# Memory tokens turned before their root is known, and weight tiles loaded ahead of x and the tables

## The chip, the cores and the metric

One core of one Trainium2 chip runs the kernel. The metric is the device time of one execution in microseconds; lower is better.

## The reference, cut to what matters

The kernel computes four parallel branches and a second block with two mixers and four feed-forward layers, all for 256 tokens of width 1024. The change touches the fourth branch only, cross attention to 256 memory tokens, whose keys and values come first in the kernel. Cut to that part:

```python
def _rmsnorm(x, g):
    xf = x.astype(jnp.float32)
    y = xf * lax.rsqrt(jnp.mean(xf * xf, axis=-1, keepdims=True) + EPS)
    return (y * g.astype(jnp.float32)).astype(x.dtype)

# first block: m = _rmsnorm(mem, norm_mem); kv = m @ w_mem_kv  (keys 512 wide, values 512 wide)
# h = _rmsnorm(x, norm_pre); the queries and gates are columns of h @ w_in
# softmax(q @ k^T * XM_HD ** -0.5) @ v, for 4 heads of width 128
```

The root (the rsqrt) is one number for each memory token, and the product with the weights is linear, so it may be applied to a token's keys and values instead of to the token.

## The kernel before

The weights come as a stream of tiles of 128 x 2048 (1 MB); each is split by ScalarE and VectorE into a high and a low part in fp32r, and TensorE makes each product in three passes (high by high, high by low, low by high). Three slots hold tiles, and all the stream goes through one DMA queue in order of issue. The first four tiles are `mk0`, `mk1` (keys) and `mv0`, `mv1` (values) of the memory; the first is loaded and split in four pieces. Ahead of them the memory tokens are squared, their root is taken on GpSimd, VectorE scales them, TensorE turns them (a transpose, 128 columns at a time), and ScalarE and VectorE split what was turned, with the gain. The same is done for x ("pre") between the third and the fourth tile. Each engine runs its own list in order, and semaphores join the lists.

Of the kernel before, what the change touches and what calls it, by code (L numbers as in the profile page):

```python
# [104 lines left out]

CON = {}
_at = 0
for _n, _w in (("ident", 128), ("upto", 128), ("before", 128), ("ones", 128), ("causal", 256),
               ("window", 256), ("rowok", 2), ("rope", 256)):
    CON[_n] = _at  # L110
    _at += _w
# [46 lines left out]
def lay_out(a):  # L158
# [80 lines left out]
    for name, v in (("onorm", a["dn_norm"][0]), ("gmn", a["gm_norm"][0]), ("bs", a["spatial_b"][0].reshape(-1)),  # L239
                    ("dtb", np.tile(a["dt_bias"][0], TT)), ("alog", np.tile(a["a_log"][0], TT)),  # L240
                    ("sink", a["sinks"][0])):
        row[:, ROW[name]:ROW[name] + v.shape[0]] = v[None, :]
    con, level, hot = constants()
    tok = lambda v: v[0].reshape(TT, P, D).transpose(1, 0, 2)
    blk = lambda w: w[0].reshape(CMP_L // 2, P, P).transpose(1, 0, 2).reshape(P, TW)
    pos = lambda p: p[0].reshape(CMP_L // 2, P).T
    tbl = np.full((BUCKETS + 1, NSA_H), NEG, np.float32)
    tbl[:BUCKETS] = a["rel_bias_2"]
    arrays = {
        "stream": stream, "x": tok(a["x"]), "mem": tok(a["mem"]), "vec": vec, "row": row, "con": con,  # L250
        "level": level, "hot": hot,
        "spatial": a["spatial_w"][0].transpose(1, 0, 2), "bucket_bias": tbl,
        "post": np.broadcast_to(a["norm_post"][0], (P, D)),
# [8 lines left out]
def build(nc, A, out):  # L262
    ctx = ExitStack()
    with ctx:
        def sb(name, shape, dt=F32):
            return ctx.enter_context(nc.sbuf_tensor(name, shape, dt))
# [8 lines left out]
        xs = sb("xs", [P, TT, D])  # L275
        nt = sb("nt", [P, 2, KC, S], F32R)
        nth, ntl = nt[:, 0], nt[:, 1]
        vec = sb("vec", [P, NVEC])
        row = sb("row", [P, NROW])
        con = sb("con", [P, NCON])  # L280
        small = sb("small", [P, 1000])
        SCR = 14336
        with nc.sbuf_tensor("scr_a", [P, 2048], F32), nc.sbuf_tensor("nt_y", [P, 2, KC, S], F32R) as nt_y, \
# [92 lines left out]
        def split_high(act, t, i=None):  # L376

            act.wait_ge(raw_here[t % SLOTS], val(16 * (t // SLOTS + 1), by(i, 16)))
            if t >= SLOTS:
                act.wait_ge(w_used, val(t - SLOTS + 1, by(i, SLOTS)))  # L380
            n = TW if i is not None else USED.get(PLAN[t], TW)
            nc.scalar.activation(high[t % SLOTS][:, 0:n], raw[t % SLOTS][:, 0:n], ACT.Copy).then_inc(w_high, 1)  # L382
# [120 lines left out]
            return by_rows(name) or name == "f0"  # L503

        NORMS = ["mem", "pre", "post", "f0", "mx0", "f1", "f2", "mx1", "f3", "final"]
        SCALED = ["mem", "pre"]
        LATE = ["f0", "mx0", "f1", "f2", "mx1", "f3"]
        SPREAD = ["f0", "f1", "f2", "mx1", "f3"]
        norm_src = {"mem": scr[:, 0:TT * D].rearrange("p (t c) -> p t c", t=TT)}
        norm_ss = {n: tiny(TT) for n in NORMS}  # L510
        norm_ms = {n: tiny(TT) for n in NORMS}
# [24 lines left out]
        def pool_norm(pool, name, tiles=range(TT)):  # L536
            n = NORMS.index(name)
            for t in tiles:
                pool.wait_ge(norm_sum, TT * n + t + 1)
                nc.gpsimd.tensor_scalar(norm_ms[name][:, t:t + 1], norm_ss[name][:, t:t + 1], 1.0 / D, EPS, ALU.mult,  # L540
                                        ALU.add).then_inc(norm_mean, 1)
                pool.wait_ge(norm_mean, TT * n + t + 1)
                nc.gpsimd.tensor_tensor(norm_rs[name][:, t:t + 1], norm_ms[name][:, t:t + 1], power[:, 0:1],
                                        ALU.pow).then_inc(norm_root, 1)
# [36 lines left out]
        def late_at(name, chunk):  # L581
            return KC * LATE.index(name) + chunk + 1
# [32 lines left out]
        def pool_late_root(pool, name):  # L615

            pool_norm(pool, name)
            n = SPREAD.index(name)
            root_here(pool, name)
            if n:  # L620
                pool.wait_ge(late_spread, n)
            nc.gpsimd.tensor_scalar(half_rs[name], norm_rs[name], 0.5, 1.0, ALU.mult, ALU.mult)
            for t in range(TT):
                nc.gpsimd.tensor_scalar(diag[:, t, :], ident, norm_rs[name][:, t:t + 1], 1.0, ALU.mult, ALU.mult)\
                    .then_inc(late_diag, 1)

        def pe_late_root(pe, name):

            n = SPREAD.index(name)
            pe.wait_ge(late_diag, TT * (n + 1))  # L630
            pe.wait_ge(late_low, late_at(name, KC - 1))
            for t in range(TT):
                last = nc.tensor.matmul(ps[0][:, P * t:P * t + P], ones, diag[:, t, :], start=True, stop=True)
            last.then_inc(late_spread, 1)

        def act_late_root(act, name):
            n = SPREAD.index(name)
            act.wait_ge(late_spread, n + 1)
            nc.scalar.activation(root_row[:, :], ps[0][:, 0:S], ACT.Copy).then_inc(late_root, 1)

        def root_row_here(eng, name):
            eng.wait_ge(late_root, SPREAD.index(name) + 1)
# [128 lines left out]
        def bank_read(name, ins):  # L771
            ins.then_inc(bank_done[UNIT[name] % 2], 1)
# [814 lines left out]
        @block.sync  # L1587
        def _(sp):

            for t in range(TT):  # L1590
                sp.dma_start(norm_src["mem"][:, t, :], A["mem"][:, t, :]).then_inc(mem_here[t], 16)
            sp.dma_start(ident, A["con"][:, 0:P]).then_inc(ident_here, 16)
            sp.dma_start(vec[:], A["vec"]).then_inc(ident_here, 16)
            for b in range(4):
                c = slice(512 * b, 512 * b + 512)
                sp.dma_start(raw[0][:, c], A["stream"][0, :, c]).then_inc(raw_here[0] if b == 3 else first_here[b], 16)
            sp.dma_start(x[:, :, :], A["x"]).then_inc(x_here, 16)
            sp.dma_start(con[:, P:NCON], A["con"][:, P:NCON]).then_inc(row_here, 16)
            sp.dma_start(row[:], A["row"]).then_inc(row_here, 16)
            for t in range(1, SLOTS):  # L1600
                sp.dma_start(raw[t][:], A["stream"][t]).then_inc(raw_here[t], 16)
            with sp.Fori(1, (NT - 1) // SLOTS) as i:
                for c in range(SLOTS):
                    tile = sp.snap(i * SLOTS + c)
                    sp.wait_ge(w_low, i * SLOTS + (c - SLOTS + 1))
                    sp.dma_start(raw[c][:], A["stream"][bass.ds(tile, 1)].rearrange("o p w -> (o p) w"))\
                        .then_inc(raw_here[c], 16)
            t = NT - 1
            sp.wait_ge(w_low, t - SLOTS + 1)
            sp.dma_start(raw[t % SLOTS][:], A["stream"][t]).then_inc(raw_here[t % SLOTS], 16)  # L1610
            for q in range(PARTS):
                c = slice(512 * (q % 2), 512 * (q % 2) + 512)
                sp.wait_ge(norm_scaled, TT * len(SCALED) + q + 1)
                sp.dma_start(out[:, q // 2, c], xs[:, q // 2, c]).then_inc(out_written, 16)
            sp.wait_ge(out_written, 16 * PARTS)

        @block.gpsimd
        def _(pool):
# [2 lines left out]
            nc.gpsimd.memset(one_col, 1.0).then_inc(setup_done, 1)  # L1621
            pool.wait_ge(setup_done, 2)
            nc.gpsimd.memset(sw["k"], 0.0).then_inc(zeroed, 1)
            pool_norm(pool, "mem")
            pool_norm(pool, "pre")

            pool.wait_ge(turn_low, turn_done("ym"))
# [73 lines left out]
        def _(act):  # L1701
# [7 lines left out]
                act_late_turn(act, norm, range(4, KC))  # L1709
                act_norm(act, norm)  # L1710

            act_norm(act, "mem")
            act.wait_ge(ident_here, 32)
            for b in range(4):
                c = slice(512 * b, 512 * b + 512)
                act.wait_ge(raw_here[0] if b == 3 else first_here[b], 16)
                nc.scalar.activation(high[0][:, c], raw[0][:, c], ACT.Copy).then_inc(w_high if b == 3 else first_high, 1)
                act_turn(act, "mem", slice(b, b + 1))
            split_high(act, 1)
            for name, dst in (("mk0", xm["k"][:, 0:512]), ("mk1", xm["k"][:, 512:1024])):  # L1720
                act_step(act, name)
                bank_read(name, nc.scalar.activation(dst, read_bank(act, name)[:, :], ACT.Copy))
            act_step(act, "mv0")
            act.wait_ge(turn_low, turn_done("mem"))
            act_norm(act, "pre")
            act_step(act, "mv1")
            act_turn(act, "pre")
            for j in range(2):
# [230 lines left out]
        @block.vector  # L1959
        def _(dve):  # L1960
            ch = Chain(dve, "dve_chain")
            dve_norm(dve, "mem")
            for b in range(4):
                c = slice(512 * b, 512 * b + 512)
                if b == 3:
# [4 lines left out]
                    .then_inc(w_low if b == 3 else first_low, 1)  # L1970
                dve_turn(dve, "mem", slice(b, b + 1))
            split_low(dve, 1)
            dve.wait_ge(row_here, 32)
            nc.vector.tensor_scalar(neg_sink, rowof("sink", SW_H), -1.0, None, ALU.mult).then_inc(dn_setup, 1)
            dve_step(dve, "mk0")
            dve_step(dve, "mk1")
            dve_step(dve, "mv0")
            dve_norm(dve, "pre")
            dve_step(dve, "mv1")
            for j in range(2):  # L1980
                name = f"mv{j}"
                bank_read(name, nc.vector.tensor_copy(as3(xm["v"], TT)[:, :, CW * j:CW * j + CW],
                                                      r3(read_bank(dve, name), TT)))
                if j == 0:
                    dve_turn(dve, "pre")
            for name in ("xmq0", "xmq1", "xmz0"):
                dve_step(dve, name)

# [438 lines left out]

        @block.tensor
        def _(pe):
            pe.wait_ge(ident_here, 32)  # L2430
            pe_norm(pe, "mem")
            w, out_ = slot(0, KC, CW), ps[bank_of("mk0")]
            for k in range(KC):
                if k % 2 == 0:
# [8 lines left out]
            last.then_inc(w_used, 1)  # L2443
            pe_plain(pe, "mk1", "F", None, NTM)
            pe_plain(pe, "mv0", "T", None, NTM)
            pe_norm(pe, "pre")
            pe_plain(pe, "mv1", "T", None, NTM)
            pe_plain(pe, "xmq0", "F", "pre")
# [372 lines left out]
```

## Time and profile before

| what | value |
|---|---|
| time, median of 3 | 1461.89 us (1461.01 to 1462.62) |
| profiled execution | 1461.56 us, span 1459.8 us |
| TensorE busy | 1422.2 us, 97% of the span |
| VectorE, ScalarE, GpSimd busy | 934.8, 746.9, 72.1 us |
| chain that ended last | TensorE 79%, VectorE 3% |
| DMA | 239.73 MB, mean 164 GB/s |

The profile is of one execution. Busy times are sums over the span; a stretch in which TensorE stands still is seen only in the timeline and in the waits. In the timeline a row gives start, duration, engine, line, what is written and read, and in brackets the idle time before it with what ended it. A granted clock (PEclk) of 1.00 is TensorE's full speed.

### The profile page before, as it was taken

The page shows a single profiled execution, that of the slowest core. Times are in us where ns is not written, and L with a number is a line of the kernel's source. Part 1 is how long each engine was busy: PE and PEld are TensorE (multiplying, and loading weights), DVE is VectorE, ACT ScalarE, POOL GpSimd, SP SyncE. Part 2 cuts the span into 40 slices and gives each one's busy share as a digit, 9 for nine tenths or more (in the row PEclk, how much of TensorE's full clock was granted, in tenths as well). Part 3 has the DMA queues.
Part 4 walks back from the last instruction along what each step waited for, and adds up shares of the span by engine and source line. Part 5 has one row for each costly group of instructions (what it writes and reads, how often), then busy time and mean ns, then how long its engine had stood idle before and what let it go on. Part 6 is the DMA issues. An engine that isn't in the chain of part 4 may idle for free.

```text
span 1459.8 us, 24101 instructions
## 1 busy us (share of the span) xinstructions
PE 1422.2 (97%) x9468; PEld 1307.1 (90%) x9468; DVE 934.8 (64%) x1341; ACT 746.9 (51%) x1005; POOL 72.1 (5%) x99
## 2 busy tenths in 40 slices
PE   6999999999999999999999999999999999999997
PEld 6999998999998888898988888888889999988886
DVE  4546688665556656678766566766567478665656
ACT  5657474244446444457654444544445358554443
POOL 1000000010002000020030000200001000000000
PEclk9999999999999999999999999999999999999999
DMA  7442543045554555553365555665555400455552
GB/s 296 153 156 93 177 137 113 33 172 190 174 173 147 206 194 172 200 179 127 117 215 206 187 175 198 219 214 178 196 174 191 154 30 2 154 203 196 185 198 86
DMA packets 34779, 239.73 MB, mean 164 GB/s; under 512 B 4043, under 2 KB 4187, under 8 KB 6801
## 3 DMA queue, kind: packets, MB, share of 16 engines
q1 hardware_dynamic: 33264, 232.02, 46.1%
q0 software_dynamic: 1440, 6.67, 1.4%
q8 instruction: 53, 0.87, 0.2%
q14 instruction: 22, 0.17, 0.0%
HBM read 237.07 MB, written 1.08 MB: 163 GB/s over the span
## 4 chain that ended last, share of the span: by engine, by line
PE 79%; DVE 3%; issue 1%; ACT 1%; POOL 0%; DVEq 0%; POOLq 0%; ACTq 0%
PE ps L678 21%; PE ps L649 11%; PE ps L650 11%; PE ps L651 11%; PE ps L681 11%; PE ps L882 2%; PE ps L905 2%; PE ps L1153 1%; PE ps L892 1%; PE ps L2576 1%; PE ps L2568 1%; PE ps L591 1%; DVE low L388 1%; PE ps L2580 1%; PE ps L2750 1%
## 5 line engine op out<-in xcount | busy, mean ns | idle before, releaser
L388 DVE TENSOR_TENSOR low<-raw,high 128x2048 fp32r<-128x2048 f32 (+2 forms) x198 | 448.5, 2268 | 230.6 <-ACT high L382 228.3
L382 ACT ACTIVATE high<-raw 128x2048 fp32r<-128x2048 f32 (+2 forms) x198 | 373.6, 1888 | 58.4 <-PE ps L651 49.3
L678 PE MATMUL ps<-nt,high 128*128 128x512 f32 x1344 | 335.8, 392 | 0.0
L678 PEld LDWEIGHTS ps<-nt,high 128*128 128x128 f32 x1344 | 244.2, 189 | 46.3 <-issue 0.9
L681 PEld LDWEIGHTS ps<-nt,low 128*128 128x128 f32 x1344 | 183.3, 190 | 13.1
L681 PE MATMUL ps<-nt,low 128*128 128x256 f32 x1344 | 187.4, 282 | 0.0
L649 PE MATMUL ps<-nt,high 128*128 128x256 f32 x648 | 184.8, 285 | 1.5 <-DVE low L388 0.9
L650 PE MATMUL ps<-nt,high 128*128 128x256 f32 x648 | 183.3, 283 | 0.0
L651 PE MATMUL ps<-nt,low 128*128 128x256 f32 x648 | 183.3, 283 | 0.0
L649 PEld LDWEIGHTS ps<-nt,high 128*128 128x128 f32 x648 | 124.3, 192 | 2.0 <-DVE low L388 1.1
L649 PE MATMUL ps<-high,hth 128*128 128x512 f32 x320 | 125.0, 391 | 0.0
L650 PE MATMUL ps<-low,hth 128*128 128x512 f32 x320 | 125.0, 391 | 0.0
L651 PE MATMUL ps<-high,htl 128*128 128x512 f32 x320 | 124.5, 389 | 0.0
L650 PEld LDWEIGHTS ps<-nt,high 128*128 128x128 f32 x648 | 124.3, 192 | 0.0
L651 PEld LDWEIGHTS ps<-nt,low 128*128 128x128 f32 x648 | 124.3, 192 | 0.0
L1251 ACT ACTIVATE scr<-ps 128x512 f32<-128x512 f32 x44 | 26.3, 599 | 116.5 <-PE ps L681 114.7
L1267 ACT ACTIVATE hth<-scr 128x512 fp32r<-128x512 f32 x40 | 25.3, 632 | 118.0 <-PE ps L651 106.1
L651 PEld LDWEIGHTS ps<-high,htl 128*128 128x128 f32 x320 | 60.1, 188 | 12.8
L649 PEld LDWEIGHTS ps<-high,hth 128*128 128x128 f32 x320 | 60.2, 188 | 11.5
L650 PEld LDWEIGHTS ps<-low,hth 128*128 128x128 f32 x320 | 60.2, 188 | 11.0
L1320 DVE TENSOR_TENSOR scr<-ps,scr 128x512 f32<-128x512 f32 x44 | 30.4, 690 | 56.6 <-ACT scr L1251 56.6
L649 PE MATMUL ps<-high,nt 128*128 128x256 f32 (+2 forms) x208 | 64.0, 308 | 1.1 <-DVE low L388 1.1
(386 smaller groups left out, 2393.9 us busy)
## 6 DMA issues: line engine op xcount, KB each, us to landing
raw<-in_stream SPq DMA_DIRECT2D x216, 1024.0 KB, 5.0
late<-in_w POOLq DMA_DIRECT2D x1, 2048.0 KB, 8.9
scr<-bias_by_distance POOLq DMA_DIRECT2D x1, 2048.0 KB, 11.0
scr<-in_mem SPq DMA_DIRECT2D x2, 512.0 KB, 4.5
raw<-in_stream SPq DMA_DIRECT2D x4, 256.0 KB, 6.6
x<-in_x SPq DMA_DIRECT2D x1, 1024.0 KB, 8.9
out<-xs SPq DMA_DIRECT2D x4, 256.0 KB, 2.5
row<-in_row SPq DMA_DIRECT2D x1, 588.0 KB, 10.8
```

What stands on the lines that cost most here:

```text
L382: nc.scalar.activation(high[t % SLOTS][:, 0:n], raw[t % SLOTS][:, 0:n], ACT.Copy).then_inc(w_high, 1)
L388: nc.vector.tensor_tensor(low[t % SLOTS][:, 0:n], raw[t % SLOTS][:, 0:n], high[t % SLOTS][:, 0:n].bitcast(F32), ALU.subtract).then_inc(w_l ...
L649: nc.tensor.matmul(out_, stat[0], mov[0], start=first, stop=False, skip_group_check=True)
L650: nc.tensor.matmul(out_, stat[0], mov[1], start=False, stop=False, skip_group_check=True)
L651: return nc.tensor.matmul(out_, stat[1], mov[0], start=False, stop=last, skip_group_check=True)
L678: nc.tensor.matmul(r3(bank, 2), wt[0][:, k, col:col + P], nt[:, :, k, :], start=k == 0, stop=False, skip_group_check=True)
L681: last = nc.tensor.matmul(bank[:, S:2 * S], wt[1][:, k, col:col + P], nth[:, k, :], start=False, stop=k == KC - 1, skip_group_check=True)
L882: last = nc.tensor.matmul(ps[a % 2][:, c], u["q"][:, P * t:P * t + P], u["k"][:, 0:c.stop - c.start], start=True, stop=True)
L905: last = nc.tensor.matmul(ps[6 + a % 2][:, d * t:d * t + d], at_p[a % 2][:, c.start + P * kt:c.start + P * kt + P], u["v"][kt], start=kt = ...
L1251: nc.scalar.activation(r3(ff["sg"], 2), halves(gate_ps)[1], ACT.Copy).then_inc(ff_gcross, 1)
L1267: nc.scalar.activation(hth[:, :, :], r3(ff["h"], 2), ACT.Copy).then_inc(ff_hhigh, 1)
L1320: nc.vector.tensor_tensor(r3(ff["g"], 2), halves(gate_ps)[0], r3(ff["sg"], 2), ALU.add).then_inc(ff_gsum, 1)
```

## The change

The memory tokens are no longer scaled before they are turned: TensorE turns them as they are loaded, while ScalarE squares them, now around the splits of the first tiles. Their root is multiplied onto the values by VectorE as it reads them from PSUM (one instruction for each 128 tokens, in place of one copy), and onto the keys by one VectorE product over 128 x 1024 with a row that TensorE spreads over the partitions (two products of `ones` with a diagonal). The loads of the second and third weight tiles are issued ahead of x, `con` and `row`. The gains (`vec`) become columns of `con`, loaded with the identity in one transfer between the two loads of memory tokens. The squares of x start after the tile `mk0`, and its scaling comes after the split that follows `mk1`.

```diff
--- before.py
+++ after.py
@@ -105,7 +105,7 @@
 
 CON = {}
 _at = 0
-for _n, _w in (("ident", 128), ("upto", 128), ("before", 128), ("ones", 128), ("causal", 256),
+for _n, _w in (("ident", 128), ("gains", NVEC), ("upto", 128), ("before", 128), ("ones", 128), ("causal", 256),
                ("window", 256), ("rowok", 2), ("rope", 256)):
     CON[_n] = _at
     _at += _w
@@ -241,13 +241,14 @@
                     ("sink", a["sinks"][0])):
         row[:, ROW[name]:ROW[name] + v.shape[0]] = v[None, :]
     con, level, hot = constants()
+    con[:, CON["gains"]:CON["gains"] + NVEC] = vec
     tok = lambda v: v[0].reshape(TT, P, D).transpose(1, 0, 2)
     blk = lambda w: w[0].reshape(CMP_L // 2, P, P).transpose(1, 0, 2).reshape(P, TW)
     pos = lambda p: p[0].reshape(CMP_L // 2, P).T
     tbl = np.full((BUCKETS + 1, NSA_H), NEG, np.float32)
     tbl[:BUCKETS] = a["rel_bias_2"]
     arrays = {
-        "stream": stream, "x": tok(a["x"]), "mem": tok(a["mem"]), "vec": vec, "row": row, "con": con,
+        "stream": stream, "x": tok(a["x"]), "mem": tok(a["mem"]), "row": row, "con": con,
         "level": level, "hot": hot,
         "spatial": a["spatial_w"][0].transpose(1, 0, 2), "bucket_bias": tbl,
         "post": np.broadcast_to(a["norm_post"][0], (P, D)),
@@ -275,9 +276,9 @@
         xs = sb("xs", [P, TT, D])
         nt = sb("nt", [P, 2, KC, S], F32R)
         nth, ntl = nt[:, 0], nt[:, 1]
-        vec = sb("vec", [P, NVEC])
         row = sb("row", [P, NROW])
         con = sb("con", [P, NCON])
+        vec = con[:, CON["gains"]:CON["gains"] + NVEC]
         small = sb("small", [P, 1000])
         SCR = 14336
         with nc.sbuf_tensor("scr_a", [P, 2048], F32), nc.sbuf_tensor("nt_y", [P, 2, KC, S], F32R) as nt_y, \
@@ -503,9 +504,9 @@
             return by_rows(name) or name == "f0"
 
         NORMS = ["mem", "pre", "post", "f0", "mx0", "f1", "f2", "mx1", "f3", "final"]
-        SCALED = ["mem", "pre"]
+        SCALED = ["pre"]
         LATE = ["f0", "mx0", "f1", "f2", "mx1", "f3"]
-        SPREAD = ["f0", "f1", "f2", "mx1", "f3"]
+        SPREAD = ["mem", "f0", "f1", "f2", "mx1", "f3"]
         norm_src = {"mem": scr[:, 0:TT * D].rearrange("p (t c) -> p t c", t=TT)}
         norm_ss = {n: tiny(TT) for n in NORMS}
         norm_ms = {n: tiny(TT) for n in NORMS}
@@ -619,24 +620,29 @@
             root_here(pool, name)
             if n:
                 pool.wait_ge(late_spread, n)
-            nc.gpsimd.tensor_scalar(half_rs[name], norm_rs[name], 0.5, 1.0, ALU.mult, ALU.mult)
+            if name in half_rs:
+                nc.gpsimd.tensor_scalar(half_rs[name], norm_rs[name], 0.5, 1.0, ALU.mult, ALU.mult)
             for t in range(TT):
                 nc.gpsimd.tensor_scalar(diag[:, t, :], ident, norm_rs[name][:, t:t + 1], 1.0, ALU.mult, ALU.mult)\
                     .then_inc(late_diag, 1)
 
+        def root_bank(name):
+            return ps[6 if name == "mem" else 0]
+
         def pe_late_root(pe, name):
 
             n = SPREAD.index(name)
             pe.wait_ge(late_diag, TT * (n + 1))
-            pe.wait_ge(late_low, late_at(name, KC - 1))
+            if name in LATE:
+                pe.wait_ge(late_low, late_at(name, KC - 1))
             for t in range(TT):
-                last = nc.tensor.matmul(ps[0][:, P * t:P * t + P], ones, diag[:, t, :], start=True, stop=True)
+                last = nc.tensor.matmul(root_bank(name)[:, P * t:P * t + P], ones, diag[:, t, :], start=True, stop=True)
             last.then_inc(late_spread, 1)
 
         def act_late_root(act, name):
             n = SPREAD.index(name)
             act.wait_ge(late_spread, n + 1)
-            nc.scalar.activation(root_row[:, :], ps[0][:, 0:S], ACT.Copy).then_inc(late_root, 1)
+            nc.scalar.activation(root_row[:, :], root_bank(name)[:, 0:S], ACT.Copy).then_inc(late_root, 1)
 
         def root_row_here(eng, name):
             eng.wait_ge(late_root, SPREAD.index(name) + 1)
@@ -1587,18 +1593,17 @@
         @block.sync
         def _(sp):
 
-            for t in range(TT):
-                sp.dma_start(norm_src["mem"][:, t, :], A["mem"][:, t, :]).then_inc(mem_here[t], 16)
-            sp.dma_start(ident, A["con"][:, 0:P]).then_inc(ident_here, 16)
-            sp.dma_start(vec[:], A["vec"]).then_inc(ident_here, 16)
+            sp.dma_start(norm_src["mem"][:, 0, :], A["mem"][:, 0, :]).then_inc(mem_here[0], 16)
+            sp.dma_start(con[:, 0:CON["upto"]], A["con"][:, 0:CON["upto"]]).then_inc(ident_here, 16)
+            sp.dma_start(norm_src["mem"][:, 1, :], A["mem"][:, 1, :]).then_inc(mem_here[1], 16)
             for b in range(4):
                 c = slice(512 * b, 512 * b + 512)
                 sp.dma_start(raw[0][:, c], A["stream"][0, :, c]).then_inc(raw_here[0] if b == 3 else first_here[b], 16)
-            sp.dma_start(x[:, :, :], A["x"]).then_inc(x_here, 16)
-            sp.dma_start(con[:, P:NCON], A["con"][:, P:NCON]).then_inc(row_here, 16)
-            sp.dma_start(row[:], A["row"]).then_inc(row_here, 16)
             for t in range(1, SLOTS):
                 sp.dma_start(raw[t][:], A["stream"][t]).then_inc(raw_here[t], 16)
+            sp.dma_start(x[:, :, :], A["x"]).then_inc(x_here, 16)
+            sp.dma_start(con[:, CON["upto"]:NCON], A["con"][:, CON["upto"]:NCON]).then_inc(row_here, 16)
+            sp.dma_start(row[:], A["row"]).then_inc(row_here, 16)
             with sp.Fori(1, (NT - 1) // SLOTS) as i:
                 for c in range(SLOTS):
                     tile = sp.snap(i * SLOTS + c)
@@ -1621,7 +1626,8 @@
             nc.gpsimd.memset(one_col, 1.0).then_inc(setup_done, 1)
             pool.wait_ge(setup_done, 2)
             nc.gpsimd.memset(sw["k"], 0.0).then_inc(zeroed, 1)
-            pool_norm(pool, "mem")
+            pool.wait_ge(ident_here, 16)
+            pool_late_root(pool, "mem")
             pool_norm(pool, "pre")
 
             pool.wait_ge(turn_low, turn_done("ym"))
@@ -1709,20 +1715,23 @@
                 act_late_turn(act, norm, range(4, KC))
                 act_norm(act, norm)
 
-            act_norm(act, "mem")
-            act.wait_ge(ident_here, 32)
+            act_norm(act, "mem", (0,))
+            act.wait_ge(ident_here, 16)
             for b in range(4):
                 c = slice(512 * b, 512 * b + 512)
                 act.wait_ge(raw_here[0] if b == 3 else first_here[b], 16)
                 nc.scalar.activation(high[0][:, c], raw[0][:, c], ACT.Copy).then_inc(w_high if b == 3 else first_high, 1)
                 act_turn(act, "mem", slice(b, b + 1))
             split_high(act, 1)
+            act_norm(act, "mem", (1,))
             for name, dst in (("mk0", xm["k"][:, 0:512]), ("mk1", xm["k"][:, 512:1024])):
                 act_step(act, name)
                 bank_read(name, nc.scalar.activation(dst, read_bank(act, name)[:, :], ACT.Copy))
+                if name == "mk0":
+                    act.wait_ge(norm_sum, TT)
+                    act_norm(act, "pre")
             act_step(act, "mv0")
-            act.wait_ge(turn_low, turn_done("mem"))
-            act_norm(act, "pre")
+            act_late_root(act, "mem")
             act_step(act, "mv1")
             act_turn(act, "pre")
             for j in range(2):
@@ -1959,7 +1968,6 @@
         @block.vector
         def _(dve):
             ch = Chain(dve, "dve_chain")
-            dve_norm(dve, "mem")
             for b in range(4):
                 c = slice(512 * b, 512 * b + 512)
                 if b == 3:
@@ -1970,19 +1978,25 @@
                     .then_inc(w_low if b == 3 else first_low, 1)
                 dve_turn(dve, "mem", slice(b, b + 1))
             split_low(dve, 1)
-            dve.wait_ge(row_here, 32)
-            nc.vector.tensor_scalar(neg_sink, rowof("sink", SW_H), -1.0, None, ALU.mult).then_inc(dn_setup, 1)
             dve_step(dve, "mk0")
             dve_step(dve, "mk1")
+            dve_norm(dve, "pre")
             dve_step(dve, "mv0")
-            dve_norm(dve, "pre")
             dve_step(dve, "mv1")
             for j in range(2):
                 name = f"mv{j}"
-                bank_read(name, nc.vector.tensor_copy(as3(xm["v"], TT)[:, :, CW * j:CW * j + CW],
-                                                      r3(read_bank(dve, name), TT)))
+                src, dst = r3(read_bank(dve, name), TT), as3(xm["v"], TT)[:, :, CW * j:CW * j + CW]
+                for t in range(TT):
+                    last = nc.vector.tensor_scalar(dst[:, t, :], src[:, t, :], norm_rs["mem"][:, t:t + 1], None, ALU.mult)
+                bank_read(name, last)
                 if j == 0:
                     dve_turn(dve, "pre")
+            root_row_here(dve, "mem")
+            wait_bank(dve, "mk0")
+            wait_bank(dve, "mk1")
+            ch.link(nc.vector.tensor_tensor(r3(xm["k"], 4), r3(xm["k"], 4), rep(root_row[:, :], 4), ALU.mult))
+            dve.wait_ge(row_here, 32)
+            nc.vector.tensor_scalar(neg_sink, rowof("sink", SW_H), -1.0, None, ALU.mult).then_inc(dn_setup, 1)
             for name in ("xmq0", "xmq1", "xmz0"):
                 dve_step(dve, name)
 
@@ -2427,8 +2441,15 @@
 
         @block.tensor
         def _(pe):
-            pe.wait_ge(ident_here, 32)
-            pe_norm(pe, "mem")
+            pe.wait_ge(ident_here, 16)
+            for t in range(TT):
+                pe.wait_ge(mem_here[t], 16)
+                for b, _, chunks in turn_banks("mem"):
+                    for c in chunks:
+                        at = 256 * (c - 2 * b) + P * t
+                        last = nc.tensor.transpose(ps[b][:, at:at + P], norm_src["mem"][:, t, P * c:P * c + P], ident)
+                    if t == TT - 1:
+                        last.then_inc(turned, 1)
             w, out_ = slot(0, KC, CW), ps[bank_of("mk0")]
             for k in range(KC):
                 if k % 2 == 0:
@@ -2443,6 +2464,8 @@
             last.then_inc(w_used, 1)
             pe_plain(pe, "mk1", "F", None, NTM)
             pe_plain(pe, "mv0", "T", None, NTM)
+            pe.wait_ge(row_here, 32)
+            pe_late_root(pe, "mem")
             pe_norm(pe, "pre")
             pe_plain(pe, "mv1", "T", None, NTM)
             pe_plain(pe, "xmq0", "F", "pre")
```

## Rows read from the trace of the kernel before

**Rows 1.** Timeline, all engines, 7 to 12.1 us.

```profile
7.88 3.65 PE L565 MATMUL ps<-con,xs 128*128 128x128 f32 x16 [7.88 <-DVE xs L554]
...
9.02 0.63 ACT L1717 ACTIVATE high<-raw 128x512 fp32r<-128x512 f32 x1 [1.71 <-DMA raw<-in_stream]
...
10.29 0.84 ACT L464 ACTIVATE nt_m<-ps,vec 128x256 fp32r<-128x256 f32 x2 [0.64 <-PE ps L565]
```

**Rows 2.** Timeline, then the table by stretches (PE, PEld, DVE, ACT, POOL busy, PEclk, DMA), 18 to 27 us.

```profile
18.77 1.91 ACT L382 ACTIVATE high<-raw 128x2048 fp32r<-128x2048 f32 x1 [3.91 <-DMA raw<-in_stream]
...
23.06 0.39 PE L649 MATMUL ps<-nt_m,high 128*128 128x256 f32 x1 [3.00 <-DVE low L388]
...
23.00:26.60 3.60, 3.54 (x17) 3.54 (x18) 3.34 (x4) 2.57 (x3) 0.00 (x0) 0.55 0.68 214
```

**Rows 3.** Timeline around the turn of x, 32 to 54 us.

```profile
32.90 1.05 ACT L533 ACTIVATE xs<-x 128x1024 f32<-128x1024 f32 x1
...
36.85 1.09 PE L565 MATMUL ps<-con,xs 128*128 128x128 f32 x8 [0.53 <-DVE xs L554]
...
38.32 1.09 PE L565 MATMUL ps<-con,xs 128*128 128x128 f32 x8 [0.37 <-DVE xs L554]
...
53.39 2.29 DVE L388 TENSOR_TENSOR low<-raw,high 128x2048 fp32r<-128x2048 f32 x1 [3.89 <-ACT high L382]
```

## Prediction

> TensorE bounds this kernel: it is busy for 97% of the span, and from the second weight tile on a tile costs it about 5.8 us while ScalarE and VectorE split one in 1.91 and 2.29 us. Time is therefore won where TensorE stands still, and the change acts on four such places in the first 40 us.
>
> First product [rows 1]: ScalarE splits the first piece of weights at 9.02 and then waits 0.64 us for the turned memory tokens. Turning them unscaled drops the square, root and scaling that lead to 7.88, so the turn is done by then. I count 0.6 us.
>
> Second tile [rows 2]: TensorE stops from 20.06 to 23.06, for a tile whose split starts only at 18.77, on landing. With x and both tables (2.2 MB) behind it, it lands some 5 us earlier; ScalarE then takes it after the four first pieces, near 14.9, VectorE is done near 19.1, and the first tile's products end near 19.4. The 3.0 us go.
>
> Clock [rows 2]: after that stop 3.6 us run at a granted clock of 0.55, with products every 0.21 us instead of 0.12. Without the stop that is 1.6 us less.
>
> Turn of x [rows 3]: waits of 0.53 and 0.37 us on the scaling, whose squares start only at 32.90, after a split. The squares now come two tiles earlier: 0.9 us less.
>
> Added on TensorE: two small products that spread the root, with their waits 0.5 us. VectorE's multiplication of the keys, about 1.2 us by half a 2.29 us split, falls where VectorE idles 3.89 us before its next split [rows 3], so it costs nothing.
>
> Sum: 0.6 + 3.0 + 1.6 + 0.9 - 0.5 = 5.6 us less, and nothing behind waits on a fixed time, so 1456.3 us.
>
> The strongest way to a slower kernel is that the third or fourth tile, the tables or the new root chain stop TensorE once more, with another half-clock stretch, while shifted waits later meet more of these (220 to 260 us already shows 0.96): 1465 us.
>
> I expect 1456.3 us, range 1454.5 to 1458.7; faster 0.91, within 0.2% 0.07, slower 0.02.

## The result, and the profile after

Ratios are to executions of the kernel before on the same chip, and what stands in brackets behind a ratio or a gain is its 95% interval.

| | time, median | range | ratio to before |
|---|---|---|---|
| before | 1461.82 us | 1460.72 to 1463.42 | |
| changed kernel | 1458.93 us | 1456.25 to 1462.35 | 0.9977 (0.9970 to 0.9984) |

By the ratio the change gives 3.4 us (2.3 to 4.4). The profiled execution of the changed kernel took 1459.37 us with a span of 1457.6 us, 2.2 us less than the span before.

The four places at the head, in the changed kernel. First product: the timeline of TensorE from the start (start, duration, engine, line, operands, and in brackets the idle time before with what ended it):

```profile
4.89 3.94 PE L2450 MATMUL ps<-con,scr 128*128 128x128 f32 x16 [4.89 <-DMA con<-in_con]
...
11.60 0.58 PE L655 MATMUL ps<-nt_m,high 128*128 128x256 f32 x1 [2.77 <-DVE nt_m L480]
```

Against [rows 1] the turn begins at 4.89 instead of 7.88, as soon as the identity is there, and the first product stands at 11.60 instead of 12.09. It is now VectorE's split of the turned tokens that TensorE waits for.

Second tile: ScalarE's timeline, the split of the second tile and the square behind it.

```profile
14.22 1.95 ACT L383 ACTIVATE high<-raw 128x2048 fp32r<-128x2048 f32 x1
16.03 1.11 ACT L534 ACTIVATE xs<-scr 128x1024 f32<-128x1024 f32 x1
...
20.45 1.05 ACT L534 ACTIVATE xs<-x 128x1024 f32<-128x1024 f32 x1
```

The split follows the four first pieces without idle time at 14.22, where it waited 3.91 us for the tile and began at 18.77 in [rows 2]. The squares of x begin at 20.45 (32.90 in [rows 3]). TensorE waited for two things in the first 45 us, this being its whole list of waits (total, times, longest):

```profile
PE ps L2450 <- DMA con<-in_con: 4.9, 1, 4.9
PE ps L655 <- DVE nt_m L480: 2.8, 1, 2.8
```

The clock behind it: the table by stretches for the same 3.6 us as in [rows 2] (busy times of PE, PEld, DVE, ACT and POOL, then the granted clock, DMA share, GB/s).

```profile
23.00:26.60 3.60, 3.60 (x32) 3.60 (x32) 0.65 (x1) 2.53 (x3) 0.69 (x2) 1.00 0.99 410
```

32 products start in it instead of 17, at a granted clock of 1.00 instead of 0.55.

Turn of x: the spreading of the root and the turn, TensorE's timeline.

```profile
31.04 0.61 PE L639 MATMUL ps<-scr,con 128*128 128x128 f32 x4
31.48 1.91 PE L566 MATMUL ps<-con,xs 128*128 128x128 f32 x16
```

Neither has idle time before it. In [rows 3] the turn came in two halves at 36.85 and 38.32 with 0.53 and 0.37 us of waits. The VectorE product for the keys is cheap and hidden:

```profile
40.82 1.21 DVE L1997 TENSOR_TENSOR scr<-scr 128x1024 f32<-128x1024 f32 x1
...
47.22 2.29 DVE L389 TENSOR_TENSOR low<-raw,high 128x2048 fp32r<-128x2048 f32 x1 [2.79 <-ACT high L383]
```

VectorE still stands idle for 2.79 us before the second split behind it.

So at 42 us of the kernel before, where both are in the fourth tile, the changed kernel is 6.1 us ahead. Where this goes is seen in the products of the feed-forward layers whose stationary operand is the hidden vector (`hth`). The tile view gives their shortest, median and longest duration in ns and the start of the first and the last. Before, then after:

```profile
L649 PE MATMUL ps<-high,hth x320: 389/389/396, 465.1 to 1446.0; 128*128 128x512 f32 x160
```

```profile
L655 PE MATMUL ps<-high,hth x320: 392/395/397, 457.9 to 1443.8; 128*128 128x512 f32 x160
```

The first of them starts at 465.1 before and 457.9 after, 7.2 us earlier; the last at 1446.0 and 1443.8, only 2.2 us earlier. And one takes 395 ns instead of 389. Durations overlap, so the cost is better read from start to start. These products come in 40 blocks of 24, which take `hth` and its low part `htl` in turn. Here is one block in the kernel before, its first product and the product behind its last:

```profile
481.74 0.40 PE L649 MATMUL ps<-high,hth 128*128 128x512 f32 x1
...
487.21 0.39 PE L678 MATMUL ps<-nt,high 128*128 128x512 f32 x1
```

And the same in the changed kernel:

```profile
474.65 0.39 PE L655 MATMUL ps<-high,hth 128*128 128x512 f32 x1
...
480.25 0.40 PE L684 MATMUL ps<-nt,high 128*128 128x512 f32 x1
```

That is 5.47 us and 5.60 us for 24 products, 227.9 and 233.3 ns each. In the kernel before the first five of a block take 228 to 236 ns and all that follow 226 or 227; in the changed kernel the block never settles, and its products take 229 to 235 ns to the end.

Pairing each product with the same one of the other kernel, counted from the last, gives this lead of the changed kernel over the kernel before:

| time before, us | 42 | 229 | 252 | 425 | 459 | 665 | 777 | 1106 | 1290 | last product |
|---|---|---|---|---|---|---|---|---|---|---|
| lead, us | 6.1 | 6.1 | 6.0 | 7.0 | 7.2 | 5.8 | 5.9 | 3.0 | 3.7 | 2.1 |

It shrinks in the three stretches of feed-forward layers (459 to 665, 777 to 1106, 1290 to the end) and grows a little between them.

The text of these layers is the same in both kernels; what differs is the addresses. They follow from the sizes in the kernel, in bytes per partition, each rounded up to a multiple of 32 by the allocator. Before, `vec` (468, rounded to 480) and `con` (5128, rounded to 5152) took 5632 bytes. Now `con` alone takes 5596, rounded to 5600. Every tensor behind it (`small`, `scr` with `nt_y` and `nt_m` in it, `yth`, `ytl`, `hth`, `htl`, `late`) stands 32 bytes lower: `hth` starts 153568 bytes above the first high weight tile instead of 153600. The weight tiles, x and `nt` stand ahead of `vec` and didn't move.

### The profile page after: what moved, and what is told of

It is laid out like the page before. It is cut to its first block, busy times and chain, and to the rows that moved or that the text cites. A ratio compares the mean times of both kernels' runs of the same rounds, so it can differ in the third digit from the quotient of the medians.

```text
span 1457.6 us, 24117 instructions
## 1 busy us (share of the span) xinstructions
PE 1424.1 (98%) x9472; PEld 1302.4 (89%) x9472; DVE 934.6 (64%) x1342; ACT 747.0 (51%) x1006; POOL 71.5 (5%) x101
## 4 chain that ended last, share of the span: by engine, by line
PE 79%; DVE 3%; issue 1%; ACT 1%; POOL 0%; DVEq 0%; POOLq 0%; ACTq 0%
PE ps L684 21%; PE ps L655 12%; PE ps L657 11%; PE ps L656 11%; PE ps L687 11%; PE ps L888 2%; PE ps L911 2%; PE ps L1159 1%; PE ps L898 1%; PE ps L2599 1%; PE ps L2591 1%; PE ps L592 1%; DVE low L389 1%; PE ps L2603 1%; PE ps L2773 1%
```

## The experiments

In the table, "hth" is the mean time from the start of a 512-column product with `hth` as the stationary operand and the high weights moving to the start of the next, "nt_m" the same for a 256-column product with `nt_m` as the stationary operand; "drift" is how much is lost or gained against the kernel before between 252 us and the last product, in the profiled executions. "Clock" is the mean granted clock of a kernel's executions; it is lower where they had more half-clock stretches.

| kernel | median, us | ratio (95%) | clock | hth, ns | nt_m, ns | drift, us |
|---|---|---|---|---|---|---|
| before | 1461.82 | | 0.9933 | 228.2 | 120.0 | |
| changed | 1458.93 | 0.9977 (0.9970 to 0.9984) | 0.9962 | 233.1 | 116.6 | 3.9 lost |
| changed, old addresses | 1455.15 | 0.9956 (0.9943 to 0.9970) | 0.9962 | 228.3 | 120.0 | 0.2 gained |
| before, +32 bytes | 1464.46 | 1.0017 (1.0008 to 1.0026) | 0.9946 | 233.8 | 118.3 | 3.5 lost |
| before, order of loads alone | 1457.09 | 0.9967 (0.9955 to 0.9979) | 0.9965 | 228 | 120 | 0.1 gained |
| changed, old order, old addresses | 1460.68 | 0.9990 (0.9981 to 0.9999) | 0.9944 | 228 | 120 | 1.9 lost |
| before, +64 bytes | 1462.75 | 1.0002 (0.9993 to 1.0012) | 0.9962 | 234.0 | 113.9 | 2.4 lost |
| before, +128 bytes | 1466.37 | 1.0027 (1.0014 to 1.0040) | 0.9942 | 232.2 | 118.6 | 4.7 lost |

Measured beside the first four of these experiments the kernel before was at 1462.35 us (the clock in its row is of these 22 executions), beside the last two at 1462.57 and 1462.77.

### The changed kernel with the old addresses

```diff
+        gap = sb("gap", [P, 8])
         small = sb("small", [P, 1000])
```

> The changed kernel with 32 unused bytes per partition ahead of the table of small values, so that every tensor from there on (scr, nt_y, nt_m, yth, ytl, hth, htl, late) stands where it stood in the kernel before, at a multiple of 64 bytes; the instructions are the same. Theory of addresses (the change gained 6.1 us in the first 36 us and gave 3.9 back because those tensors slid by 32 bytes): the products with hth and htl go back from 233 to 227 ns each and the 256-column products with nt_m and nt_y from 117 to 120 ns; 1455.0 us. Rival (the loss comes from the shifted instruction streams or from phases of the engines and the clock): products stay at 233 ns and the time at 1458.9 us.

Measured: 1455.15 us, ratio 0.9956, where the changed kernel has 0.9977. The same tile view:

```profile
L656 PE MATMUL ps<-high,hth x320: 389/389/396, 457.4 to 1438.0; 128*128 128x512 f32 x160
```

The median is back at 389 ns, and the lead no longer shrinks: 7.7 us at 252 us, 7.9 at the last product. (The lead at 252 us is larger than 6.1 because this execution had no half-clock stretch near 240 us, where the kernel before had one.) The mean granted clock is the same for both kernels, 0.9962. Nothing differs from the changed kernel but the addresses, so the rival falls: the shifted instruction streams are all still there. The theory of addresses stands for the 3.9 us.

### The kernel before, moved by 32 bytes

```diff
+        gap = sb("gap", [P, 8])
         small = sb("small", [P, 1000])
```

> The kernel before with 32 unused bytes per partition ahead of the table of small values: no instruction differs, only the addresses of the tensors behind it, which leave multiples of 64 bytes as in the changed kernel. Theory of addresses: the products with hth and htl slow from about 228 to 233 ns, those with nt_m and nt_y quicken from 120 to 117 ns, and the kernel takes 1465.7 us, 3.9 more. Rival (instruction streams, phases): 1461.8 us, no change.

Measured: 1464.46 us, ratio 1.0017, which is 2.5 us (1.2 to 3.8) more: the direction and the products as expected, the size below the 3.9 us forecast for it. The profile:

```profile
L650 PE MATMUL ps<-high,hth x320: 395/396/398, 463.5 to 1448.9; 128*128 128x512 f32 x160
```

From 252 us to the last product the profiled execution loses 3.5 us. Half-clock stretches hide part of such a loss in the median: this execution had none near 240 us, where the kernel before had one, which gave it 1.6 us. Where both kernels have a mean granted clock of 0.996, two executions of each, the times are 1464.3 and 1461.2 us, 3.1 apart. Empty bytes alone make the unchanged program slower.

### The order of the loads alone

```diff
+            for t in range(1, SLOTS):
+                sp.dma_start(raw[t][:], A["stream"][t]).then_inc(raw_here[t], 16)
             sp.dma_start(x[:, :, :], A["x"]).then_inc(x_here, 16)
...
-            for t in range(1, SLOTS):
-                sp.dma_start(raw[t][:], A["stream"][t]).then_inc(raw_here[t], 16)
```

> The kernel before with only the two loads of the second and third weight tile moved ahead of x and the tables. Theory (the order of the loads carries the gain at the head): the stop of 3.0 us ahead of the second tile and the half-clock stretch behind it (1.66 us) go, the turn of x keeps its waits of about 0.9 us; 1457.2 us. Rival (the root taken off the path carries it): at most 1 us of the 6.1 is gained, 1461 us.

Measured: 1457.09 us, ratio 0.9967, 4.8 us less (3.1 to 6.6). The waits of TensorE in the first 45 us, and its timeline at the turn of x:

```profile
PE ps L565 <- DVE xs L554: 8.7, 3, 7.7
PE ps L649 <- DVE nt_m L479: 0.6, 1, 0.6
```

```profile
32.16 1.10 PE L565 MATMUL ps<-con,xs 128*128 128x128 f32 x8 [0.53 <-DVE xs L554]
33.63 1.09 PE L565 MATMUL ps<-con,xs 128*128 128x128 f32 x8 [0.37 <-DVE xs L554]
```

The stop ahead of the second tile is gone and the waits of the turn are what they were. At 42 us the lead is 4.7 us of the 6.1, and it doesn't shrink: it is 6.3 at 252 us (1.6 of it from having no half-clock stretch near 240 us) and 6.4 at the last product. The order of two loads is by itself at least as fast as the whole change: the intervals of the two ratios overlap a little, but at a mean granted clock of 0.996 it took 1457.2 and 1458.0 us and the whole change 1459.1 to 1459.5.

### The unscaled turn alone

The changed kernel with `gap` as above, and the two loads back behind x, `con` and `row`.

> The changed kernel with the loads back in the order of before (x and the tables ahead of the second and third weight tile), and with the 32 bytes that put the tensors back at their old addresses. Theory (the order of the loads carries the gain): the stop ahead of the second tile comes back at 3.2 us with the half-clock stretch behind it, only the waits around the turn of x (0.9) are gained and the spreading of the root (0.45) is paid; 1461.3 us. Rival (the unscaled turn carries it): 1457 us or less.

Measured: 1460.68 us, ratio 0.9990, 1.5 us less (0.1 to 2.8). The timeline of TensorE:

```profile
23.19 0.58 PE L656 MATMUL ps<-nt_m,high 128*128 128x256 f32 x1 [4.40 <-DVE low L390]
```

The stop is back, at 4.40 us, with half-clock products behind it, and at 42 us the lead is 0.1 us. The 1.9 us in the table come from half-clock stretches, which in this execution were longer at 440 us and had one more at 650 us; its products take what they take in the kernel before. The measured ratio allows a little more than the 0.5 us expected, but not the rival's 4 or 5. Added up, the two halves give 4.8 + 1.5 = 6.3 us, and the changed kernel with the old addresses measured 6.4 (4.4 to 8.3).

### The kernel before, moved by 64 and by 128 bytes

```diff
+        gap = sb("gap", [P, 16])      # and [P, 32] in the other
         small = sb("small", [P, 1000])
```

> The kernel before with 64 unused bytes per partition in the place where the run before had 32: the same tensors move, by twice as much, and stay at multiples of 64 bytes. Theory (what counts is the place within 64 bytes): the products with hth and htl stay at 227 to 228 ns, those with nt_m and nt_y at 120 ns, and the time at 1461.8 us. Rival (any shift against the weight tiles costs): 233 ns and about 1465 us.

> The kernel before with 128 unused bytes per partition in the same place, so that the tensors move further than in either shifted kernel so far, but keep their place within 128 bytes, as hth and the weight tiles both have it at 0. Theory (what counts is the place within 128 bytes, relative to the weight tiles at 0; shifts of 32, 64 and 96 bytes all gave 233 ns with hth): the products with hth and htl are back at 227 to 228 ns and those with nt_m and nt_y at 120 ns; 1461.8 us. Rival (any move away from the old addresses): 233 ns with hth, and 256-column products under 119 ns.

Measured: 1462.75 us (ratio 1.0002) and 1466.37 us (ratio 1.0027). By tile view, 64 bytes first:

```profile
L650 PE MATMUL ps<-high,hth x320: 393/398/398, 462.1 to 1447.3; 128*128 128x512 f32 x160
```

```profile
L650 PE MATMUL ps<-high,hth x320: 390/392/404, 464.1 to 1450.2; 128*128 128x512 f32 x160
```

And the groups with `nt_m` as the stationary operand (count, busy, mean ns), in the kernel before and in the same two:

```profile
L649 PE MATMUL ps<-high,nt_m 128*128 128x256 f32 x96 | 27.2, 284 | 0.0
```

```profile
L650 PE MATMUL ps<-high,nt_m 128*128 128x256 f32 x96 | 26.7, 278 | 0.0
```

```profile
L650 PE MATMUL ps<-high,nt_m 128*128 128x256 f32 x96 | 27.1, 282 | 0.0
```

Both finer theories fell. At +64 the time is where it was expected, but not for the reason given: the products with `hth` are at 234 ns. Those with `nt_m` and `nt_y` have quickened to 114 and 115 ns, which pays for part of it, and the profiled execution still loses 2.4 us behind 252 us. The rest is hidden by fewer half-clock stretches: the mean granted clock is 0.9962 where the kernel before beside it had 0.9935, and at 0.996 the six executions took 1462.6 to 1464.1 us where those of the kernel before took 1461.5 and 1461.6. At +128 the products with `hth` stay slow (232 ns). So neither the place within 64 bytes nor that within 128 is the rule. What the runs do show is that each of four moves (-32, +32, +64, +128 bytes) slows the 512-column products with `hth` by 4 to 6 ns and quickens the 256-column ones with `nt_m` by 1 to 6 ns. By the sizes in the kernel, `hth`, `htl`, `nt_m`, `nt_y`, `yth` and `ytl` stand a multiple of 2048 bytes above the first high weight tile in the kernel before (`hth` 75 times 2048). Whether that is the rule wasn't tried.

## Why the prediction was right in direction and too large in size

The prediction was 1456.3 us (1454.5 to 1458.7), faster with a chance of 0.91. The median is 1458.93 us, 2.9 us below 1461.82, faster by 3.4 us (2.3 to 4.4) by the ratio. It is faster as forecast, by about 60% of the 5.6 us that were forecast. The median is 0.2 us above the range; the ratio applied to the 1461.89 us that the prediction started from gives 1458.5, just inside it.

**The main cause of the outcome is two effects against each other.** Loading the second and third weight tile ahead of x and the tables removes TensorE's stop ahead of the second tile: with that alone the kernel took 1457.09 us, ratio 0.9967 (0.9955 to 0.9979). Merging `vec` into `con` slid `hth`, `htl` and the tensors around them by 32 bytes, and the 960 products with `hth` and `htl` as stationary operands became 5 to 6 ns longer each: with 32 unused bytes that undo the slide, the changed kernel took 1455.15 us, ratio 0.9956 (0.9943 to 0.9970), instead of 0.9977, at the same mean granted clock (0.9962).

In the two profiled executions, both at a mean granted clock of 0.996, these two effects leave the changed kernel 2.1 us ahead, which is the 6.1 gained at the head less the 3.9 lost behind. The measured 3.4 us (2.3 to 4.4) is more. The 22 executions of the kernel before beside the experiments had a mean granted clock of 0.9933, those of the changed kernel 0.9962, so the kernel before ran at half clock for longer. That this makes the rest is argued and not shown, and the prediction had no term for it.

**The head, point by point.** The prediction counted 0.6 us for an earlier first product, 3.0 for the stop before the second tile, 1.6 for the clock behind it and 0.9 for the waits at the turn of x, less 0.5 for spreading the root: 5.6. The lead in the trace at 42 us is 6.1 us.

- First product: it starts 0.49 us earlier (11.60 for 12.09), but the second tile's products, which follow it without a gap, could have begun only 0.15 us earlier. In both kernels products go at 0.21 us until about 16.5 to 16.9 us, and the changed one does 24 of them at that pace where the other does 20. The term was too large by 0.45 us.
- The stop: gone. The split of the second tile starts at 14.22 us (14.9 was forecast), and its products at 19.75 instead of 23.06. From the last product of the first tile to the first of the second it is 3.17 us less.
- The clock: the second tile takes 5.68 us instead of 7.34, 1.66 less; 1.6 was forecast. (With the old addresses it takes 5.76, 1.58 less; the rest is the 256-column products with `nt_m`, which the slide made shorter.) The granted clock from 23.0 to 26.6 us is 1.00 instead of 0.55. Products at 0.21 and 0.12 us are its two levels, 1.2 and 2.4 GHz; the Trainium skill, TensorE: Matmul & The Clock Gate, "What's actually happening", names the same two as the only ones, and by that the 0.55 is an average over a stretch with a change in it, which the rows of 0.21 and then 0.12 us agree with.
- The turn of x: from the last product of the third tile to the first of the fourth it is 2.23 us instead of 3.12, 0.9 less with the spreading of the root (0.44 us) already in it. The forecast was 0.9 less 0.5, so 0.4 net: from start to start the two waits cost about 1.2 us, not the 0.53 and 0.37 in the brackets.

That the head came out close to its sum is partly luck: 0.45 us too much in the first term and 0.5 too little in the last cancel. The four add up to 5.9 us, and the third tile gave another 0.14 (5.64 to 5.50 us), which at the old addresses is not there.

**The step that failed** is the sentence that nothing behind waits on a fixed time, so that the gain reaches the end. It looked for lost time only in waits. TensorE is 97% busy, and the time was lost in the products themselves: all of TensorE's idle time from 252 us to the last product is 9.8 us before and 10.3 after, so waits can't account for 3.9. The change was priced as instructions and waits moved at the head; that merging two tables also moves the addresses of everything allocated behind them was no term of the sum. Its price in the profile, start to start: +5.2 us in the 960 products with `hth` and `htl` (228.2 to 233.1 ns, 228.3 to 233.3, 226.9 to 233.2), +1.1 in the 512-column products of the gates and their partners (`nt` by weights), and by subtraction about -2.4 in all the rest, mainly the 256-column products whose operands moved too (with `nt_y` 119.9 to 117.0 ns, with `yth` 120.0 to 118.4); 3.9 us from 252 us to the end. That the unchanged kernel lost 2.5 us (1.2 to 3.8) by 32 unused bytes, and its `hth` products went to 233.8 ns, shows that no instruction of the change is needed for it.

**Rivals.** The strongest way to a slower kernel was a new stop at the third or fourth tile, the tables or the root. None came: TensorE has no wait between 11.60 us and 45 us. Half-clock stretches later on do shift from execution to execution, but the changed kernel with the old addresses doesn't drift from 252 us to the end (7.7 us ahead, then 7.9), so they aren't where the 3.9 us went.

**What carries the gain.** The change is named for the unscaled turn first, but with the loads in the old order it gave 1.5 us (0.1 to 2.8).

**What stays open** is which property of the address counts. Moves of the same tensors by +64 and +128 bytes left the `hth` products at 234 and 232 ns, so it isn't the place within 64 or 128 bytes. Nor is it shown why a block of these products settles at 227 ns in one placement and not in the others. By the Trainium skill, SBUF — State Buffer, "Operand start alignment", an fp32 operand starts at a multiple of 4 bytes; the page adds: "This is about legality, not speed". All addresses here keep to it; the measured difference is one of speed alone.

## What to carry to other kernels

Where one queue feeds a bound engine, look at the first stop of that engine and put ahead in the queue what ends it: here two loads of 1 MB moved ahead of 2.2 MB gave 4.8 us (3.1 to 6.6), the larger part of what reworking the norm and the order gave together. When the sizes of tensors change, compare the addresses of those allocated behind, and compare the time of the same product, start to start, in a stretch that the change doesn't touch; a lead that shrinks steadily without waits can be this, and here 32 unused bytes brought it back. A time that didn't move can hide several effects: with all these tensors moved up by 64 unused bytes the ratio was 1.0002, with one group of products 2.5% slower, another 5% faster, and fewer half-clock stretches than in the kernel before. So compare executions of like granted clock before you say that nothing changed.

## What the runs showed of the hardware

- A product's time depends on where its operands stand in SBUF, with the clock and the shapes the same: 227 to 228 ns against 232 to 234 for 512 columns with `hth`, 120 against 114 to 119 for 256 columns with `nt_m`. The 256-column products whose two operands didn't move (those with `nt`) kept 119.3 to 119.9 ns in all of these kernels.
- It depends also on which products ran just ahead. The 512-column products with `nt` and weights, whose operands didn't move either, come in groups of eight. In the 36 groups that follow directly on a block of `hth` products they took 226.7 ns before and 230.6 in the changed kernel, which is all of the 1.1 us above; in the other 136 groups they took 230.0 in both. With the old addresses the 36 groups are back at 226.7.
- At a granted clock of 1.00 a 512-column product of these takes 226.9 ns or more in the mean from start to start, and none took less than 224. The Trainium skill, TensorE: Matmul & The Clock Gate, "Wait — 56ns, not 53.3ns?", states 215.7 ns for back-to-back products of 512 columns at that clock. These are fp32r products with a weight load each, and for them the measurement decides.
- From the first product to about 16.9 us products took 0.21 us each, the pace of the half clock, though the granted clock of that stretch reads 1.00 (from 10 to 15 us in both kernels). Over that stretch the pace of the products tells more than that column.
- The half-clock stretches are not the same in each execution of one kernel: the kernel before had three between 20 and 450 us, the changed kernel two, the changed kernel with old addresses one. The twenty times of the changed kernel spread over 6.1 us, and the seven shortest (1456.25 to 1456.99) all have a mean granted clock of 0.998, the others 0.994 to 0.996. The kernel before, in 22 executions, had 0.992 to 0.996.
